# Handing half of a depthwise convolution and the ALiBi bias of the attention scores from VectorE to GpSimd

### Which function is being tuned?

```python
h = rmsnorm(x, norm_mix[l]);  p = h @ w_in[l]          # 2048 -> 4608 columns
y_b = diff_attention(q, k, v, ...)    # 8 heads, ALiBi bias, chunk mask, two softmax maps
y_a = multiscale_pool(a_in, ...)      # trailing means of 2, 4, 8, 16 positions
y_c = conformer_conv(c_in, ...)       # GLU -> causal depthwise conv, 31 taps -> LayerNorm -> swish -> linear
x = x + concat([y_b, y_a, y_c]) @ w_out[l]
h = rmsnorm(x, norm_ffn[l]);  gu = h @ w_ffn_in[l]     # 2048 -> 2 * 5504
x = x + (silu(conv3(gu[..., :D_FF])) * gu[..., D_FF:]) @ w_ffn_out[l]
```

### What does the change do?

Three things change.

1. The convolution is split. VectorE keeps tiles 0 and 1 (62 of the 124 multiply-adds of a layer, two behind each piece). GpSimd takes tiles 2 and 3 and does each tap as a product and a sum over both tiles at once: 31 products and 31 sums of 128x512 for each layer, each waiting for the one before it. GpSimd's LayerNorm sum now waits for VectorE's half (`conv_done`) and its own (`pconv_done`).
2. The bias tile of each head, `negdist * slope_h`, is made by GpSimd (`head_bias`: a multiply of 128x1 and one of 128x256), two tiles ahead in a double buffer; `maxes` waits for it, takes a maximum in place of a minimum, and a further VectorE instruction writes the negated maxima (`nmx`) that `exps` takes as its bias. The factors of 2^(h+1) on q and of -1 on k go.
3. The waits follow: `max_ready` counts one for each head in place of four.

```diff
-                def halves(tile, banks, scales=(1.0,) * NT):
+                def halves(tile, banks):
...
                 def exps(h):
-                    act.wait_ge(max_ready, 4 * (l * NH + h + 1))
+                    act.wait_ge(max_ready, l * NH + h + 1)
...
-                            nc.scalar.activation(e, e, ACT.Exp, bias=mx[:, h, 2 * b + m:2 * b + m + 1], scale=-1.0,
+                            nc.scalar.activation(e, e, ACT.Exp, bias=nmx[:, h, 2 * b + m:2 * b + m + 1],
...
-                taps = [(k, i) for k in range(CONV_K) for i in range(NT)]
+                taps = [(k, i) for k in range(CONV_K) for i in range(2)]
...
-                        settle(NT - 1 - (i if k == CONV_K - 1 else 0))
+                        settle(1 - (i if k == CONV_K - 1 else 0))
...
                 def maxes(h):
-                    if h == 0:
-                        dve.wait_ge(consts_loaded, 16)
+                    dve.wait_ge(bias_ready, l * NH + h + 1)
                     dve.wait_ge(scores_done, l * NH + h + 1)
-                    nc.vector.memset(held[:], 0.0)
+
+                    step(nc.vector.memset(nmx[:, h, :], 0.0))
                     for b in range(2):
                         for m, bank in enumerate((S0, S1)):
                             sl = slice(b * P, P + 2 * P * b)
-                            nc.vector.tensor_tensor_reduce(
-                                out=E[:, h % 2, m, sl], in0=bank[:, sl], in1=dist[:, P * (1 - b):S],
-                                scale=2.0 ** -(h + 1), scalar=3.0e38, op0=ALU.add, op1=ALU.min,
-                                accum_out=mx[:, h, 2 * b + m:2 * b + m + 1]).then_inc(max_ready, 1)
+                            step(nc.vector.tensor_tensor_reduce(
+                                out=E[:, h % 2, m, sl], in0=bank[:, sl], in1=bias[:, h % 2, P * (1 - b):S], scale=1.0,
+                                scalar=-3.0e38, op0=ALU.add, op1=ALU.max, accum_out=mx[:, h, 2 * b + m:2 * b + m + 1]))
+                    settle()
+                    nc.vector.tensor_scalar(nmx[:, h, :], mx[:, h, :], -1.0, None, ALU.mult).then_inc(max_ready, 1)
...
-                    at(19 + n, conv, NT * n, NT * n + NT)
+                    at(19 + n, conv, 2 * n, 2 * n + 2)
...
-                pool.wait_ge(conv_done, l * NT + NT)
+                def head_bias(h):
+
+                    if h >= 2:
+                        pool.wait_ge(max_ready, l * NH + h - 1)
+                    else:
+                        pool.wait_ge(acc_done, l * TILES + 1)
+                    hold_waits()
+                    nc.gpsimd.tensor_scalar(bias[:, h % 2, :], negdist, 2.0 ** (-8.0 * (h + 1) / NH), None,
+                                            ALU.mult).then_inc(bias_ready, 1)
+
+                head_bias(0)
+                head_bias(1)
+
+                pool.wait_ge(params_loaded, (l + 1) * 16)
+                pool.wait_ge(glu_ready, l + 1)
+                for k in range(CONV_K):
+                    w = par[:, P_DW + 2 * CONV_K + k:P_DW + 3 * CONV_K + k + 1:CONV_K]
+                    step(nc.gpsimd.tensor_tensor(sq[:], glu[:, 2:4, k:k + S], w[:, :, None].to_broadcast([P, 2, S]),
+                                                 ALU.mult))
+                    settle()
+                    acc = gt[:, 2:4, 0:S] if k else par[:, P_DB + 2:P_DB + 4][:, :, None].to_broadcast([P, 2, S])
+                    ins = nc.gpsimd.tensor_tensor(gt[:, 2:4, 0:S], sq[:], acc, ALU.add)
+                    if k < CONV_K - 1:
+                        step(ins)
+                        settle()
+                    else:
+                        ins.then_inc(pconv_done, 1)
+                head_bias(2)
+                head_bias(3)
+
+                pool.wait_ge(conv_done, l * 2 + 2)
+                pool.wait_ge(pconv_done, l + 1)
```

More of the change, by code:

```diff
@@ L81 @@
 NCON = K_IC + 4 * 16
-HEAD_SCALE = {g: tuple(2.0 ** (h + i + 1) for i in range(4)) for g, h in ((Q0, 0), (Q1, 4))}
 SCORE_AT = (41, 44, 47, 50, 57, 60, 62, 65)
@@ L116, in lam_init @@
     return 0.8 - 0.6 * math.exp(-0.3 * l)
-STEPS = {"dve": 231, "loop": 5, "pool": 59}
+STEPS = {"dve": 211, "loop": 5, "pool": 128}
 SEEN = {}
@@ L169, in program @@
             attT = sb("attT", [P, 3 * P], f32, mixers)
+            bias = sb("bias", [P, 2, S], f32, mixers)
             junk = sb("junk", [P, 2, P], f32, mixers)
@@ L172, in program @@
             mx = sb("mx", [P, NH, 4], f32, mixers)
+            nmx = sb("nmx", [P, NH, 4], f32, mixers)
             sm = sb("sm", [P, NH, 4], f32, mixers)
@@ L186, in program @@
         lam_in, lam_prod = lam_all[:, 0:256], lam_all[:, 256:384]
-        dist, ident, ones = con[:, K_ND:K_ND + S], con[:, K_ID:K_ID + P], con[:, K_ON:K_ON + P]
+        negdist, ident, ones = con[:, K_ND:K_ND + S], con[:, K_ID:K_ID + P], con[:, K_ON:K_ON + P]
         raw_landed = [sem(f"raw_landed{s}") for s in range(RING)]
@@ L217, in program @@
         conv_done = sem("conv_done")
+        pconv_done = sem("pconv_done")
         presummed = sem("presummed")
@@ L230, in program @@
         qkv_ready = sem("qkv_ready")
+        bias_ready = sem("bias_ready")
         scores_done = sem("scores_done")
@@ L371, in hi @@
                     nc.scalar.activation(whi[:, s, :], raw[:, s, :], ACT.Copy).then_inc(hi_ready, 1)
-                def halves(tile, banks, scales=(1.0,) * NT):
+                def halves(tile, banks):
                     for i, b in enumerate(banks):
                         act.wait_ge(acc_done, l * TILES + tile + i + 1)
-                        nc.scalar.activation(half[:, i, :], ps[b][:, S:2 * S], ACT.Copy,
-                                             scale=scales[i]).then_inc(half_ready, 1)
+                        nc.scalar.activation(half[:, i, :], ps[b][:, S:2 * S], ACT.Copy).then_inc(half_ready, 1)
                 def halves_a(g):
@@ L384, in halves_a @@
                         act.wait_ge(glu_ready, l + 1)
[L385 removed]
+                    halves(TA[g], A_BANKS[g])
                 def residual_hi(g, tile, gains):
@@ L664, in lo, with add_halves @@
                     nc.vector.tensor_tensor(wlo[:, s, :], raw[:, s, :], whi[:, s, :], ALU.subtract).then_inc(lo_ready, 1)
-                def add_halves(tile, banks, dst, h0, scales=None):
+                def add_halves(tile, banks, dst, h0):
                     for i, b in enumerate(banks):
                         dve.wait_ge(half_ready, l * HALVES + h0 + i + 1)
[L669 to L674, removed]
+                        nc.vector.tensor_tensor(dst[i], ps[b][:, 0:S], half[:, i, :], ALU.add) \
+                            .then_inc(evacuated, 1 if i < len(banks) - 1 else NT - i)
                     dve.wait_ge(evacuated, l * TILES + tile + NT + CREDIT)
@@ L746, in evac_qk @@
                     t, h = (qT, kT)[g in (K0, K1)], (0 if g in (Q0, K0) else 4)
-                    add_halves(TA[g], A_BANKS[g], [t[:, h + i, :] for i in range(NT)], H0[g],
-                               HEAD_SCALE[g] if g in HEAD_SCALE else None)
-                    scale = HALF ** -0.5 if t is qT else -1.0
+                    add_halves(TA[g], A_BANKS[g], [t[:, h + i, :] for i in range(NT)], H0[g])
+                    scale = HALF ** -0.5 if t is qT else 1.0
                     nc.vector.scalar_tensor_tensor(out=t[:, h:h + 4, :], in0=t[:, h:h + 4, :], scalar=scale,
@@ L1022, in _, with hold_waits @@
             step, settle = st.step, st.settle
+            def hold_waits():
+                settle()
+                step(nc.gpsimd.tensor_tensor(held[:, 1:2], held[:, 0:1], held[:, 0:1], ALU.mult))
+            step(nc.gpsimd.memset(held[:], 0.0))
+            settle()
             def square_sum(chunks, done, wait):
@@ L1060, in _ @@
                 nc.gpsimd.tensor_tensor(sq[:, 0, :], sq[:, 0, :], sq[:, 1, :], ALU.add).then_inc(presummed, 1)
+                head_bias(4)
+                head_bias(5)
                 pool.wait_ge(presummed, l * 2 + 1)
@@ L1065, in _ @@
                 nc.gpsimd.tensor_tensor(sq[:, 0, :], sq[:, 0, :], sq[:, 1, :], ALU.add).then_inc(presummed, 1)
+                head_bias(6)
+                head_bias(7)
                 pool.wait_ge(pool_in, l + 1)
@@ L1199, in scores @@
                     else:
-                        pe.wait_ge(max_ready, 4 * (l * NH + h))
+                        pe.wait_ge(max_ready, l * NH + h)
                     for b in range(2):
@@ L1241, in pool_products @@
                         if i == 0:
-                            pe.wait_ge(max_ready, 4 * (l * NH + NH))
+                            pe.wait_ge(max_ready, l * NH + NH)
                         elif i == 2:
@@ L1328, in _ @@
             last.then_inc(stat_done, 1)
-    assert SEEN == STEPS, (SEEN, STEPS)
+    assert SEEN == STEPS, SEEN
 def lay_out(a):
@@ L1389, in lay_out @@
     q, k = P + np.arange(P)[:, None], np.arange(S)[None]
-    consts[:, K_ND:K_ND + S] = np.where(k // CHUNK <= q // CHUNK, np.abs(q - k), 1e30)
```

(1 more changed line is left out.)

2 lines of the change are left out of this document (added).

### Where does the old version spend its time?

One profiled execution on the slowest core, in us unless ns is written; L12 is line 12 of the kernel. 1 busy time (PEld: TensorE's weight loads), 2 busy tenths in 40 slices (PEclk: granted clock), 3 DMA queues, 4 the chain that ended last, 5 costly groups with the idle time before them and its releaser, 6 DMA issues.

```text
span 2135.2 us, 35664 instructions
## 1 busy us (share of the span) xinstructions
PE 2095.3 (98%) x11874; PEld 1818.4 (85%) x11874; DVE 1462.4 (68%) x2049; ACT 1073.1 (50%) x1504; POOL 155.0 (7%) x158
## 2 busy tenths in 40 slices
PE   7999999999999999999999999999999999999997
PEld 6878888888888888888888788888888888888886
DVE  7897777667666665554479977777666676655555
ACT  5447644555555554443363575455455554544433
POOL 4001122000000000110000001310000000001110
PEclk9999999999999999999999999999999999999999
DMA  7544355565555655556655444565555656555553
GB/s 253 176 161 154 128 194 186 181 199 191 187 186 184 199 187 189 190 176 195 196 203 182 151 148 158 175 200 189 192 190 177 199 187 192 188 189 192 190 189 137
DMA packets 108530, 391.77 MB, mean 183 GB/s; under 512 B 12176, under 2 KB 12688, under 8 KB 108176
## 3 DMA queue, kind: packets, MB, share of 16 engines
q1 hardware_dynamic: 107136, 386.98, 55.3%
q10 hardware_dynamic: 1296, 3.55, 0.5%
HBM read 388.38 MB, written 2.10 MB: 183 GB/s over the span
## 4 chain that ended last, share of the span: by engine, by line
PE 85%; DVE 7%; issue 5%; POOL 1%; ACT 1%; DVEq 0%; DMA 0%; SPq 0%; ACTq 0%; POOLq 0%
PE bank L1094 53%; PE bank L1095 27%; DVE gt L713 3%; DVE wlo L664 2%; PE bank L1163 2%; PE bank L1152 1%; PE bank L1154 1%; PE bank L1153 1%; POOL ssq L1033 0%; POOL sq L1030 0%; ACT whi L371 0%; DVE qT L670 0%; DMA x<-xT 0%; DVE E L761 0%; DVE x L1015 0%
## 5 line engine op out<-in xcount | busy, mean ns | idle before, releaser
L664 DVE TENSOR_TENSOR wlo<-raw,whi 128x1024 fp32r<-128x1024 f32 x728 | 912.0, 1260 | 613.0 <-ACT whi L371 612.1
L1094 PE MATMUL bank<-xg,whi 128*128 128x512 f32 x3648 | 1281.6, 396 | 21.1 <-DVE wlo L653 8.3
L371 ACT ACTIVATE whi<-raw 128x1024 fp32r<-128x1024 f32 x728 | 763.6, 1056 | 747.9 <-PE bank L1095 704.3
L1095 PE MATMUL bank<-xg,wlo 128*128 128x256 f32 x3648 | 1020.9, 280 | 0.0
L1094 PEld LDWEIGHTS bank<-xg,whi 128*128 128x128 f32 x3648 | 687.2, 188 | 182.3 <-issue 13.4
L1095 PEld LDWEIGHTS bank<-xg,wlo 128*128 128x128 f32 x3648 | 691.3, 190 | 0.2
L1094 PE MATMUL bank<-hidden,whi 128*128 128x512 f32 x1376 | 486.0, 396 | 0.3
L1095 PE MATMUL bank<-hidden,wlo 128*128 128x256 f32 x1376 | 388.1, 282 | 0.0
L1094 PEld LDWEIGHTS bank<-hidden,whi 128*128 128x128 f32 x1376 | 258.7, 188 | 63.5 <-DVE wlo L664 1.6
L1095 PEld LDWEIGHTS bank<-hidden,wlo 128*128 128x128 f32 x1376 | 258.6, 188 | 0.0
L1094 PE MATMUL bank<-mix,whi 128*128 128x512 f32 x512 | 182.3, 398 | 0.4 <-DVE mix L839 0.4
(11 more groups left out here) (137 smaller groups left out, 1004.8 us busy)
## 6 DMA issues: line engine op xcount, KB each, us to landing
raw<-wstream SPq DMA_DIRECT2D x729, 512.0 KB, 3.4
pw_sb<-pww ACTq DMA_DIRECT2D x2, 1024.0 KB, 5.5
x<-xT SPq DMA_DIRECT2D x3, 512.0 KB, 8.7
outT<-x SPq DMA_DIRECT2D x6, 256.0 KB, 2.1
x<-xT SPq DMA_DIRECT2D x2, 256.0 KB, 4.2
raw<-wstream SPq DMA_DIRECT2D x2, 256.0 KB, 4.0
poolw_sb<-poolw ACTq DMA_DIRECT2D x2, 256.0 KB, 3.4
outT<-x SPq DMA_DIRECT2D x1, 512.0 KB, 3.0
```

What stands on the lines that cost most here:

```text
L371: nc.scalar.activation(whi[:, s, :], raw[:, s, :], ACT.Copy).then_inc(hi_ready, 1)
L664: nc.vector.tensor_tensor(wlo[:, s, :], raw[:, s, :], whi[:, s, :], ALU.subtract).then_inc(lo_ready, 1)
L1094: nc.tensor.matmul(ps[bank][:], whi[:, s, blk * P:blk * P + P], mov, start=first, stop=False)
L1095: return nc.tensor.matmul(ps[bank][:, 0:S], wlo[:, s, blk * P:blk * P + P], mov[:, 0:S], start=False, stop=last)
```

### How fast was the old version?

| | |
|---|---|
| median of three executions | 2137.0 us (2136.87 to 2138.7) |
| the profiled execution's own time | 2137.0 us |
| its span in the trace | 2135.2 us |
| PE (TensorE matmul) busy | 2095.3 us, 98% |
| DVE (VectorE) busy | 1462.4 us, 68% |
| ACT (ScalarE) busy | 1073.1 us, 50% |
| POOL (GpSimd) busy | 155.0 us, 7% |
| mean granted clock of TensorE | 0.996 of full |

### What was expected?

TensorE was the bound, level with VectorE in the first-tap stretch. Per layer 60 x 1.05 = 63.0 us of holds less 17.8 of relief gave 45.2, plus 1 for clock: 46.2; 2137.0 + 92.4 = 2229 us, range 2190 to 2257.

### Faster or slower?

Change in run time: +3.0%.

The changed kernel takes 2200.8 us (median of four, 2198.72 to 2202.6), the kernel before, in its four runs beside it, 2136.9: a ratio of 1.030, 95% interval 1.0286 to 1.0314. The profiled execution has a span of 2200.1 us.

The account below looks back on a forecast made before the run.

Parts of the forecast that it names:

- What bounds the kernel: Mixer stage: TensorE bounds but waits for VectorE at K0, Q0, V0 evacuations; 6.5 us a layer, 13 us in two, winnable.
- GpSimd takes turns with VectorE, one for one: Between pieces, each GpSimd convolution instruction delays one VectorE instruction: three a piece, 5.1 us against TensorE's 2.8; chance 0.68.
- the rival with fewer turns: GpSimd delays VectorE only twice a piece, stretching all 31 pieces to 49; 36 us a layer, 2209 us; chance 0.12.
- the near ends of the neighbours: The range 2190 to 2257 was drawn beyond the likeliest case's own 2209 to 2241 to include parts of neighbouring cases.
- the one without a hold: GpSimd's convolution finds its ports free, VectorE keeps 17.8 us of slack, TensorE wins 6.5 us a layer; 2124; chance 0.05.
- I take 1.05 for both: Each GpSimd product or sum of 128x512 in the convolution delays a VectorE instruction by 1.05 us.
- The lower bound of the prediction: Least mean delay per GpSimd instruction: (0.72 + 1.05) / 2 = 0.88 us, 10 us less a layer, 2209.
- The marks named for the profile: Signs expected in the profile after: slower `wlo` and taps, GpSimd's last sum near 175, K0's evacuation near 181.
- I add 1 us, of 0 to 4: Before K0's evacuation: TensorE, waiting nearly half its time, runs partly at its lower clock, adding 1 us a layer.
- The rest, taken at nothing: Added VectorE instruction per head (4 us uncovered) and sixteen GpSimd bias tiles (at most 8 us) counted as zero.
- longer holds: Each GpSimd convolution instruction delays VectorE for its whole 1.28 us; 59 a layer, +1, 2257 us; chance 0.06.
- TensorE at the lower level all along: TensorE at 1.2 GHz takes 5.1 us a piece, level with VectorE; some 52 us a layer, 2241; chance 0.06.

### Why was the prediction right, and where it was off?

What bounds the kernel: right. The relief was counted at 17.8 us of slack on VectorE and 13 us to be won in all; the run without GpSimd's convolution won 13.5.

That GpSimd takes turns with VectorE, one for one, and that VectorE becomes the bound: right, as the starts in the timelines show. The time alone would not have told: 2200.8 us lies nearer to the 2209 of the rival with fewer turns than to 2229, and that it is in the range is owed to the near ends of the neighbours that the range took in. The trace decides. That rival fell because GpSimd's last sum starts at 162.8, far from piece 49, and the one without a hold fell by the holds. The reason given for the turns was thinner than it looked: GpSimd's pause between two holds, put at 0.31 us, is 81.97 - 80.64 = 1.33 less 0.96, which is 0.37, against VectorE's shortest instruction of 0.40. The turns themselves are in the rows, and in the run with one tile there are four in a piece; that the pause is what makes them one for one was argued and is not shown.

The step that failed in size is the price of a hold, "I take 1.05 for both". It measured 0.88: of the six holds above, those of the products cost 0.84, 0.79 and 0.79 us (mean 0.81), those of the sums 0.94, 0.94 and 0.99 (mean 0.96). 60 x 1.05 = 63.0 us were put in; from 69.2 to 169.7 are 100.5 us, less 48.4 of own work, 52.1, which is 59 holds of 0.88. That is 10.9 of the 12.8 us by which the sum was too high in layer 1 (46.2 against 33.4). The other 1.9 are the 1 us added for the clock and 0.9 us that come back behind K0's evacuation. Two inferences stood behind it. The price of the sum was read from a row with other operands (1.10 us, and again 1.09 when that very instruction was put in), and the product's from one whose second operand, `rstd`, is full along the row and broadcast over the tiles only; the convolution's weight is one element for the whole row, and the run with a full operand shows that this is cheaper, by 0.95 - 0.81 = 0.14 us each, 31 x 0.14 = 4.3 us a layer. That is less than half of the 10.9; a product with a full operand still holds for less than the 1.05 taken from half of the 128x1024 one. Part of that is the halving itself: from 128x256 to 128x512 the mean hold grew from 0.39 to 0.88, more than twofold, so half of a hold at 128x1024 says too much for 128x512. The lower bound of the prediction, 0.88, is the measured mean by luck: it was made of 0.72 for a product and 1.05 for a sum, and they cost 0.81 and 0.96. The marks named for the profile missed by the same step: the last sum came at 162.8 and not near 175, K0's evacuation at 169.7 and not near 181, `wlo` at 2.06 to 2.21 us and not 2.2 to 2.3, taps at 1.26 to 1.41 and not 1.4 to 1.5.

"I add 1 us, of 0 to 4" for TensorE at its lower level before K0's evacuation: wrong, it is nothing. The mean granted clock in the stretch is 0.92, so TensorE was at 1.2 GHz in part, but its tiles of K0 were done when VectorE came to them. The last of their matmuls is this one, 1.5 us ahead of the evacuation's start at 169.68:

```profile
167.93 0.28 PE L1135 MATMUL bank<-xg,wlo 128*128 128x256 f32 x1
```

The four parts of the evacuation then take 1.40 us without a wait in between, as in the earlier trace rows. Behind K0's evacuation the granted clock is 0.74 for 5 us and 0.90 for 4, 1.7 us lost, as forecast and as before.

"The rest, taken at nothing": right as far as can be told. The biases alone gave 2137.7 us, and behind K0's evacuation 0.9 us come back in layer 1 rather than being lost. One product in the prediction is rounded down: 8 x 0.36 is 2.88 us a piece for TensorE, not 2.8. At the full clock TensorE's pairs ahead of 167.93 start 0.35 us apart, which makes 2.8, so nothing hangs on it.

The rivals of longer holds and of TensorE at the lower level all along, 2257 and 2241, fell: a sum that the profile shows with 1.25 us undisturbed holds for 0.94 to 0.99, and the granted clock over the stretch is 0.92. By the Trainium skill (SBUF — State Buffer, Who interferes with whom) the port is held for the whole instruction. Against the length that the profile shows, these rows give 0.26 to 0.31 us less, and the measurement decides: an addition made from that length comes out too high, for 128x512 by about a third.

One sentence of the prediction goes too far, that an instruction with at most one SBUF input doesn't contend: the first tap's tensor_scalar has one, and took 1.14 us in place of 0.41. The Trainium skill (SBUF — State Buffer, Who interferes with whom) says it only of instructions outside the 2-port perf modes, and names tensor_scalar among those that can enter them; which mode this one ran in no run shows.

### What carries over to other kernels?

Before work goes from VectorE to an idle GpSimd, look for rows in which both run on SBUF data at once, with the same operands as well as the same size, and take from them how much shorter the hold is than GpSimd's own undisturbed length (0.26 to 0.31 us here). What counts is not whether GpSimd is done in time but how long each of its reading instructions holds a two-input instruction of VectorE, and here a pair took twice from VectorE what it saved it. ScalarE, which had time to spare, held nothing, and 0.19 us less in each of 31 pieces was worth nearly all that there was to win, because VectorE was the bound only over that stretch.

### What did the runs show of the hardware that was not expected?

How long GpSimd holds VectorE depends on its operands at one size: beside 128x512 a `wlo` took 0.84 us more with one operand broadcast along the row, 0.97 to 0.99 with two full ones and 1.09 with two halves of one tile. In all of them, and at 128x256, the hold of a `wlo` was 0.26 to 0.27 us shorter than GpSimd's undisturbed instruction in the profile. A GpSimd write of 128x512 without a read held no instruction of VectorE with two SBUF inputs, but a tensor_scalar with one took 0.74 and 0.81 us beside such a write and a 128x1 multiply, in place of 0.41. GpSimd's own 128x1 multiply (0.19 us alone) took up to 1.39 us beside a `wlo`.
